# Attention in a fused block pair: the order of turns, scores and mixes, and three banks in rotation

**Trace summary.** One profiled execution on the slowest core, in us unless ns is written; L12 is line 12 of the kernel. 1 busy time (PEld: TensorE's weight loads), 2 busy tenths in 40 slices (PEclk: granted clock), 3 DMA queues, 4 the chain that ended last, 5 costly groups with the idle time before them and its releaser, 6 DMA issues. The chain is left out here.

```text
span 3892.8 us, 38177 instructions
## 1 busy us (share of the span) xinstructions
PE 3560.9 (91%) x16034; PEld 2698.4 (69%) x16034; DVE 2085.7 (54%) x2207; ACT 1560.5 (40%) x1546; POOL 587.2 (15%) x286
## 2 busy tenths in 40 slices
PE   6999889999998499999999998597998899999997
PEld 2466665358853388888888886574777787787786
DVE  1055543231221888989888897557783332331332
ACT  2010111221101377777777776336772221231221
POOL 0011110000000033343333332015100010010010
PEclk8998999999999799999999999798999999999998
DMA  5200002201223499999999998200101111111111
GB/s 194 62 17 17 14 9 102 88 23 48 87 108 113 157 377 383 389 385 386 385 385 386 383 390 298 86 28 1 44 1 44 49 49 44 49 49 44 44 49 65
DMA packets 316170, 567.45 MB, mean 146 GB/s; under 512 B 14828, under 2 KB 115168, under 8 KB 316000
## 3 DMA queue, kind: packets, MB, share of 16 engines
q1 hardware_dynamic: 311392, 548.24, 38.8%
q0 software_dynamic: 4608, 16.78, 1.7%
HBM read 539.81 MB, written 25.17 MB: 145 GB/s over the span
## 5 line engine op out<-in xcount | busy, mean ns | idle before, releaser
L1541 DVE TENSOR_TENSOR expert_w_low<-arena,expert_w_high 128x2048 fp32r<-128x2048 f32 x336 | 836.9, 2526 | 131.9 <-ACT expert_w_high L1534 131.7
L1534 ACT ACTIVATE expert_w_high<-arena 128x2048 fp32r<-128x2048 f32 x384 | 736.3, 1919 | 244.9 <-PE psum L409 202.4
L409 PE MATMUL psum<-expert_w_high,xsT_high 128*128 128x512 f32 x1024 | 404.1, 395 | 7.6 <-DVE xsT_low L1702 7.6
L409 PE MATMUL psum<-expert_w_low,xsT_high 128*128 128x512 f32 x1024 | 400.0, 391 | 0.0
L409 PE MATMUL psum<-expert_w_high,xsT_low 128*128 128x512 f32 x1024 | 399.4, 390 | 0.0
L2657 DVE TENSOR_TENSOR ffn_w_low<-arena,ffn_w_high 128x1024 fp32r<-128x1024 f32 x72 | 88.2, 1226 | 533.2 <-ACT ffn_w_high L2651 533.2
L1541 POOL TENSOR_TENSOR expert_w_low<-arena,expert_w_high 128x2048 fp32r<-128x2048 f32 x48 | 233.5, 4865 | 581.8 <-ACT expert_w_high L1534 581.8
L409 PE MATMUL psum<-h3T_high,ffn_w_high 128*128 128x512 f32 x768 | 301.6, 393 | 13.7 <-DVE arena L2756 7.3
L409 PE MATMUL psum<-h3T_high,ffn_w_low 128*128 128x512 f32 x768 | 301.0, 392 | 0.0
L409 PE MATMUL psum<-h3T_low,ffn_w_high 128*128 128x512 f32 x768 | 300.7, 392 | 0.0
L422 PE MATMUL psum<-ident,arena 128*128 128x128 f32 (+2 forms) x1328 | 189.4, 281 | 116.8 <-DVE arena L1461 37.7
(11 more groups left out here) (344 smaller groups left out, 6445.4 us busy)
## 6 DMA issues: line engine op xcount, KB each, us to landing
arena<-in_expert_w_gate SPq DMA_DIRECT2D x128, 1024.0 KB, 7.9
arena<-in_expert_w_up SPq DMA_DIRECT2D x128, 1024.0 KB, 8.0
arena<-in_expert_w_down SPq DMA_DIRECT2D x128, 1024.0 KB, 8.3
arena<-in_ada_w SPq DMA_DIRECT2D x12, 2048.0 KB, 10.3
arena<-in_w_up SPq DMA_DIRECT2D x48, 512.0 KB, 3.8
arena<-in_w_in SPq DMA_DIRECT2D x44, 512.0 KB, 3.9
arena<-in_w_down SPq DMA_DIRECT2D x24, 512.0 KB, 3.7
arena<-in_x SPq DMA_DIRECT2D x4, 1024.0 KB, 15.8
```

Source lines behind the costliest of these rows:

```text
L409: mm = pe.e.matmul(out, x, y, start=(first and n == 0 and k == 0), stop=(last and n == len(pairs) - 1 and k == 2))
L1534: act.e.activation(m.expert_w[n % CUTS].high, m.staged[n % 8], ACT.Copy).then_inc(*act.done("expert_high", n))
L1541: lane.e.tensor_tensor(m.expert_w[n % CUTS].low, m.staged[n % 8], m.expert_w[n % CUTS].high.bitcast(F32), ALU.subtract).then_inc(*lane.don ...
```

**Starting point.**

- median of 3 runs: 3893.59 us (3893.45 to 3895.77)
- profiled execution, its own time: 3894.21 us
- span in the profile: 3892.8 us, 38177 instructions
- TensorE (PE) busy: 3560.9 us, 91%
- VectorE (DVE) busy: 2085.7 us, 54%
- ScalarE (ACT) busy: 1560.5 us, 40%
- GpSimd (POOL) busy: 587.2 us, 15%
- mean granted clock of TensorE: 0.959

**Reference program.**

```python
def block_attention(q, k, v):
    ...
    qg = q.reshape(B, nb, Q_BLOCK, N_KV_HEADS, GQA_GROUP, HEAD_DIM).transpose(1, 0, 2, 3, 4, 5)

    def one_block(qb):
        s = jnp.einsum("bqkgd,bskd->bkgqs", qb, k).astype(jnp.float32)
        p = jax.nn.softmax(s, axis=-1).astype(v.dtype)
        return jnp.einsum("bkgqs,bskd->bqkgd", p, v)
```

**Modification.** All engines now follow one order: the first turn of a step (z = 0) is issued ahead of the next step's scores and the second turn behind them. The folding of a group is issued one step earlier, and so is the mix of z = 0, which now comes in the group's own second step; that of z = 1 stays in the first step of the next group. Turned halves and folded outputs take banks 4, 5 and 7 in rotation, in the order of issue. The copies of the recurrent branch on ScalarE come one step earlier. GpSimd subtracts their low parts ahead of the three query cuts that come later, and its part of the earlier stage counts as ended before both.

```diff
--- before.py
+++ after.py
@@ -1,3 +1,5 @@
+import itertools
+
 import numpy as np
 
 import concourse.bass as bass
@@ -2240,9 +2242,10 @@
     for n in range(2):
         weight(n)
     lru_order(tap, branch, nothing, roots)
+    pool.end("lru")
+    pool_attention(m, pool)
     for n in range(1, 4):
         cut_qk(n)
-    pool.end("lru")
 
 
 
@@ -2272,6 +2275,53 @@
 def probT_place(m, n, z):
 
     return m.probT[(2 * (n // 2) + z) % 3][:, :, n % 2 * P:(n % 2 + 1) * P]
+
+
+def attention_order(turn, scores, total, mix):
+
+    scores(0)
+    turn(0, 0)
+    for n in range(STEPS):
+        g, s = divmod(n, 2)
+        if n + 1 < STEPS:
+            scores(n + 1)
+        turn(n, 1)
+        if s:
+            if g:
+                total(g - 1)
+            mix(g, 0)
+        elif g:
+            mix(g - 1, 1)
+        if n + 1 < STEPS:
+            turn(n + 1, 0)
+    mix(STEPS // 2 - 1, 1)
+    total(STEPS // 2 - 1)
+
+
+def shared_banks():
+
+    banks, free = {}, itertools.cycle((4, 5, 7))
+
+    def turn(n, z):
+        for b in range(2):
+            banks["turn", n, z, b] = next(free)
+
+    def total(g):
+        banks["total", g] = next(free)
+
+    attention_order(turn, nothing, total, nothing)
+    return banks
+
+
+BANKS = shared_banks()
+
+
+def turn_bank(n, z, b):
+    return BANKS["turn", n, z, b]
+
+
+def total_bank(g):
+    return BANKS["total", g]
 
 
 def pe_attention(m, pe):
@@ -2299,10 +2349,11 @@
     def turn(n, z):
         pe.wait_ge(*at("probability", n, z))
         for b in range(2):
-            pe.claim(4 + b)
-            turns(pe, m, [(m.bank(4 + b)[:, k * P:(k + 1) * P], m.prob[(2 * n + z) % 4][:, (4 * b + k) * P:(4 * b + k + 1) * P])
+            bank = turn_bank(n, z, b)
+            pe.claim(bank)
+            turns(pe, m, [(m.bank(bank)[:, k * P:(k + 1) * P], m.prob[(2 * n + z) % 4][:, (4 * b + k) * P:(4 * b + k + 1) * P])
                           for k in range(4)]).then_inc(*pe.done("probability_turned", n, z, b))
-            pe.hold(4 + b, 1, "probT_low", n, z, b)
+            pe.hold(bank, 1, "probT_low", n, z, b)
 
     def mix(g, z):
         parts = m.probT[(2 * g + z) % 3]
@@ -2316,31 +2367,17 @@
         pe.hold(6, 1, "mixed_heads", g, z)
 
     def total(g):
-        pe.claim(7)
+        pe.claim(total_bank(g))
         pe.wait_ge(*at("fold"))
         pe.wait_ge(*at("mixed_heads", g, 1))
         for s in range(2):
             for z in range(2):
-                mm = pe.e.matmul(m.bank(7)[:, (2 * s + z) * HD:(2 * s + z + 1) * HD], m.mixedT[z][:, s * P:(s + 1) * P],
+                mm = pe.e.matmul(m.bank(total_bank(g))[:, (2 * s + z) * HD:(2 * s + z + 1) * HD], m.mixedT[z][:, s * P:(s + 1) * P],
                                  m.fold, start=True, stop=True)
         mm.then_inc(*pe.done("folded_mm", g))
-        pe.hold(7, 1, "attended", g)
-
-    scores(0)
-    for n in range(STEPS):
-        g, s = divmod(n, 2)
-        if n + 1 < STEPS:
-            scores(n + 1)
-        if s == 0 and g >= 2:
-            total(g - 2)
-        turn(n, 0)
-        if g:
-            mix(g - 1, s)
-        turn(n, 1)
-    total(STEPS // 2 - 2)
-    for z in range(2):
-        mix(STEPS // 2 - 1, z)
-    total(STEPS // 2 - 1)
+        pe.hold(total_bank(g), 1, "attended", g)
+
+    attention_order(turn, scores, total, mix)
     for j in range(4):
         b = 2 * (j % 2)
         pe.claim(b, 2)
@@ -2384,7 +2421,7 @@
         for b in range(2):
             act.wait_ge(*at("probability_turned", n, z, b))
             act.e.activation(probT_place(m, n, z).high[:, 4 * b:4 * b + 4, :],
-                             m.bank(4 + b).rearrange("p (k c) -> p k c", k=4), ACT.Copy
+                             m.bank(turn_bank(n, z, b)).rearrange("p (k c) -> p k c", k=4), ACT.Copy
                              ).then_inc(*act.done("probT_high", n, z, b))
 
     def mix(g, z):
@@ -2394,20 +2431,23 @@
         act.e.activation(m.mixedT[z], m.bank(6, 2 * P), ACT.Copy).then_inc(*act.done("mixed_heads", g, z))
 
     probability(0)
+    turned(0, 0)
     for n in range(STEPS):
         g, s = divmod(n, 2)
-        turned(n, 0)
+        turned(n, 1)
         if n + 1 < STEPS:
             probability(n + 1)
-        if g:
-            mix(g - 1, s)
-        turned(n, 1)
-        if n == 1:
+        if s:
+            mix(g, 0)
+        elif g:
+            mix(g - 1, 1)
+        if n == 0:
             for c in range(LT):
                 act.wait_ge(*at("lru_out", c))
                 act.e.activation(m.lruT[c].high, m.lru_out[:, c, :], ACT.Copy).then_inc(*act.done("lru_high", c))
-    for z in range(2):
-        mix(STEPS // 2 - 1, z)
+        if n + 1 < STEPS:
+            turned(n + 1, 0)
+    mix(STEPS // 2 - 1, 1)
     for j in range(4):
         act.wait_ge(*at("attended_turned", j))
         act.e.activation(m.attT[:, j, :].high, m.bank(2 * (j % 2), T), ACT.Copy).then_inc(*act.done("att_high", j))
@@ -2433,7 +2473,7 @@
         for b in range(2):
             parts = probT_place(m, n, z)
             dve.wait_ge(*at("probT_high", n, z, b))
-            dve.e.tensor_tensor(parts.low[:, 4 * b:4 * b + 4, :], m.bank(4 + b).rearrange("p (k c) -> p k c", k=4),
+            dve.e.tensor_tensor(parts.low[:, 4 * b:4 * b + 4, :], m.bank(turn_bank(n, z, b)).rearrange("p (k c) -> p k c", k=4),
                                 parts.high[:, 4 * b:4 * b + 4, :].bitcast(F32), ALU.subtract
                                 ).then_inc(*dve.done("probT_low", n, z, b))
 
@@ -2447,21 +2487,22 @@
         dve.wait_ge(*at("lru_low", LT - 1))
         dve.wait_ge(*at("folded_mm", g))
         dve.wait_ge(*dve.turn)
-        dve.e.tensor_tensor(out, m.bank(7, 4 * HD).rearrange("p (s z c) -> p s z c", s=2, z=2),
+        dve.e.tensor_tensor(out, m.bank(total_bank(g), 4 * HD).rearrange("p (s z c) -> p s z c", s=2, z=2),
                             shares.rearrange("p (s z a) -> p s z a", s=2, z=2).broadcast_to([P, 2, 2, HD]), ALU.mult
                             ).then_inc(*dve.done("attended", g))
 
     peak(0)
+    turned(0, 0)
     for n in range(STEPS):
         g, s = divmod(n, 2)
         if n + 1 < STEPS:
             peak(n + 1)
-        turned(n, 0)
-        if s == 0 and g >= 2:
-            total(g - 2)
         turned(n, 1)
-    for g in (STEPS // 2 - 2, STEPS // 2 - 1):
-        total(g)
+        if s and g:
+            total(g - 1)
+        if n + 1 < STEPS:
+            turned(n + 1, 0)
+    total(STEPS // 2 - 1)
     for j in range(4):
         dve.wait_ge(*at("att_high", j))
         dve.e.tensor_tensor(m.attT[:, j, :].low, m.bank(2 * (j % 2), T), m.attT[:, j, :].high.bitcast(F32),
@@ -2832,7 +2873,6 @@
     pool_hgrn(m, pool)
     pool_experts(m, pool)
     pool_lru(m, pool)
-    pool_attention(m, pool)
     pool_ffn(m, pool)
```

**After the run.** The edit hardly moved the run time (-0.33%).

The changed kernel takes 3881.7 us (median of 7 runs, 3877.78 to 3882.5), the one before 3893.45 us (7 runs, 3891.57 to 3895.77). The ratio is 0.9967, with a 95% interval of 0.9957 to 0.9978: 11.75 us less, faster by 0.33%. The profiled spans are 3880.4 and 3892.8 us. The granted clock has the same mean, 0.959, and is 1.00 in the even stretch of attention in both, as shown in the earlier trace rows and here.

The account below looks back on a forecast made before the run. The prediction took attention's 32 steps to be bound by a loop over three engines, with TensorE's busy share as floor after the change. Steps 11 us plus tail 4.5 made 15.5 us saved: 3878 us, range 3872 to 3887.

Parts of the forecast that it names:

- The loop of 5.99 us a step: Attention steps: a loop over three engines, read from every other old step, which each step should keep unless TensorE limits.
- TensorE is the limit at 6.10 us: Attention steps: by TensorE's busy share no step under 0.934 x 6.53 = 6.10 us; 26 x 0.43 = 11 us saved.
- Which turn waited for a bank: Old kernel's steps: a step's first transposes wait 0.66 us for VectorE to free two banks; the third bank removes this.
- The tail: End of attention: last second turn starts sooner, what follows stays the same; 4.7 us less some 0.2 latency, 4.5 saved.
- The start: Start of attention: copies of the recurrent branch move one step earlier, counted as nothing.
- The sum: Whole kernel: 11 us from the steps plus 4.5 from the tail, 15.5 us saved, 3878 us.
- The way to the other side: Turn ahead of scores, second bank freed late every step: 6.86 us a step, 8.6 lost against 4.5 gained, 3898 us.

**Why the kernel became faster, and where the prediction held.**

The forecast was 3878 us (3872 to 3887); the kernel took 3881.7 us, against 3893.45 before.

**The main cause.** The change takes waits out of a loop that goes from TensorE (scores) to VectorE (peaks), ScalarE (exponentials, then copies of turned values) and VectorE again (low parts, which free banks). A pair of steps fell from 13.05 to 12.25 us, and 26 steps from 169.67 to 159.33. Nothing was taken out of the work: each engine only waits less. With the new order alone, the turns back in two banks, the kernel took 3884.2 us, against 3893.57 for the kernel before beside it, so the order gives 9.4 us of the 11.9; with the third bank alone, in the old order, it took 3888.3, 5.3 us less. Either alone brings the step from 6.53 to about 6.3 us, both together to 6.13. The new order needs the sooner mix: with the new order and three banks, but mixes and foldings at their old steps, ScalarE waited 4.33 us in every second step for a set of turned probabilities, and the kernel took 3931.7 us.

**The loop of 5.99 us a step: right.** The prediction read it from the steps of the old kernel that were not held up, and every second step of the changed kernel takes 5.97 us.

**"TensorE is the limit at 6.10 us": right in size, but it is not the only limit.** The prediction multiplied TensorE's busy share in the old kernel, 93.4%, by its step of 6.53 us. The step came out at 6.13, and TensorE shows busy in 80.00 of 80 us. But with the low halves of the mixes left out, 0.95 us of its work in each step, 26 steps took 159.32 us, not 0.1 us less. The steps with a folding are held at 6.27 us by a bank: the folded output takes one of the three, and the next turn must wait until VectorE, after both peaks, has written the low part of the turn just before. With no foldings but their place kept, 26 steps took 159.45 us; with the three banks left to the turns, 155.45 us, all at 5.98.

In the changed kernel this bank comes free at about 2811.07, 0.19 us ahead of the turn. The mix ahead of this turn starts its last matmul at 2811.04, 0.22 us ahead of it, where a turn whose first bank has long been free follows after 0.19 us. So the two limits lie within some 0.03 us of each other, and a busy share cannot tell them apart. The bank is shown to hold such a step when TensorE has less to do; that TensorE's full work would hold it with the bank free is read from these rows and was not tested. No kernel with all of TensorE's work had a step under 6.10 us on average, so the floor was not refuted either. The forecast had no bank in this place, and that the two limits fall together was luck.

The Trainium skill, "Perfetto Trace Analysis", section "Identifying the Most-Contended Engine", says that TensorE's matmul busy share is no good measure of how near it is to its peak, since its instructions are pipelined. The trace agrees: 80.00 of 80 us busy, and taking 0.95 us per step of its work out gained nothing.

**Which turn waited for a bank: misread.** The prediction said that it was the first turn of a step. In the kernel before TensorE stands idle for a bank once in a pair of steps, 0.66 us at 2813.21, and that is the second turn of the odd step. It waits since VectorE takes the low part of the first turn only after both peaks. The first turn was late for another reason, its place behind the scores and, in even steps, the folding; ScalarE waited 2.46 us for it:

```profile
2804.55 1.09 ACT L2386 ACTIVATE probT_high<-psum 128x512 fp32r<-128x512 f32 x2 [2.46 <-PE psum L422]
```

So the third bank and the earlier turn remove two different waits. With the third bank alone, the longest wait of TensorE's matmuls for a bank fell to 0.2 us, and ScalarE still waited up to 2.1 us for a turn. With the new order alone, ScalarE's longest wait fell to 1.6 us, and TensorE still waited up to 0.6 us for a bank.

**The tail: 3.2 us, not 4.5.** The prediction let the last second turn start 0.2 us after the last exponential and took all that follows to last as long as before. Its first half could follow the exponential (done at 2916.02), but its second half stood idle for 0.81 us and started at 2917.64, because it needs the bank of the first turn, which ScalarE copies only after the last exponential. From the start of that turn to the last folding the kernel before took 7.04 us (2929.93 to 2936.97); after the change it is 8.4 us at most (2916.02 to 2924.42). All of the 1.4 us lie in that turn: from the folding behind it (2930.80 before, 2918.24 after) to the last one both kernels take 6.2 us. So the term that was too large is the 4.5 us: it left out the wait of the turn's second half for its bank.

**The start: nothing, as said, but by two effects that cancel.** Steps 0 to 5 took 35.84 us against 35.90. Of these, steps 3 to 5 gained 0.80 us, as every later pair does, and steps 0 to 3, where the copies of the recurrent branch (3.9 us on ScalarE) now come one step earlier, lost 0.74. The prediction had reckoned with neither.

**The sum.** 10.3 + 3.2 + 0.1 = 13.6 us within attention, of 15.5 expected. Attention also began 1.1 us later in the profile after. In six profiles with the changed order on GpSimd ahead of attention this start lies between 2717.05 and 2719.91, in two with the old order at 2718.61 and 2720.43. So I read it as spread and not as an effect; no run tests it.

**The way to the other side.** The prediction's danger was that a bank freed late would let the first turn, now ahead of the scores, hold them back by 0.87 us in each step (3898 us). A hold of that form came about, at the first bank of the turn and not the second, but it costs 0.3 us and only in every second step.

**Left open.** Whether the changed kernel, with all its work, would gain the 4 us with the folded output in a place of its own was not tried. By the rows above it hardly would: the turn could start some 0.03 us sooner before TensorE's mix holds it, an estimate of 0.4 us in 13 pairs. Bank 6 has free columns, but VectorE would read them while TensorE writes the next mix into the same bank. The Trainium skill, "PSUM — Partial Sum Buffer", section "PSUM bank collisions raise a hardware error", says that two engines on one bank at the same time raise a hardware error, even at different columns; no run here shows it.

**What to carry to other kernels.**

In a loop over three engines that each work in order, write down for every buffer who frees it and what that engine does first: here the low part comes after two peaks (2.5 us), and they make the wait, more than the 0.64 us of the low part. When a pool of buffers rotates, look for the iteration in which a second user takes a place: with the foldings left out, their empty place alone cost 4.0 us in 26 steps. A busy share of 100% on the engine with the most work does not show that it is the only limit. Leave a known part of its work out and see whether the step gets shorter. If it does not, there is a second limit, and the two can fall together: then taking one of them away gains nothing.

**What was not expected of the hardware.**

The granted clock fell to 0.57 for some 4 us in the kernel with the late mixes, after TensorE had been idle for 2.27 us behind a mix, and only in every second pair of steps, though the same idle time stands in each: behind the one at 2806.55 the clock stayed at 1.00. The short step of the pair took 7.05 us with the lower clock and 5.99 without it. Seven of the 26 steps took 7.05 us, so the lower clock made this kernel some 7 us slower than its waits alone (7 x 1.05). The kernel with the mixes of high parts alone, where the idle times ahead of turns are 0.9 us, kept 1.00 in its even stretch. Why the clock fell in one pair and not in the next was not tested.
